# Hybrid attention, DeltaNet and gMLP trunk on eight cores: the last two products of the scan's chunk inverse, issued for both directions in turn

### What is the reference?

```python
def _gdn_chunk(q, k, v, g, beta, s0):
    ...
    A = jnp.where(strict, jnp.einsum('nbhid,nbhjd->nbhij', kb, kc) * decay, 0.0)
    Tinv = lax.linalg.triangular_solve(A + eye, jnp.broadcast_to(eye, A.shape), ...)
    u = Tinv @ vb
    w = Tinv @ (kb * jnp.exp(gc)[..., None])
    def step(S, xs):
        v_new = ui - wi @ S
        att = jnp.einsum('bhid,bhjd->bhij', qi, ki) * di
        o = (qi * jnp.exp(gi)[..., None]) @ S + att @ v_new
        S = S * jnp.exp(gl)[..., None] + jnp.einsum('bhcd,bhce->bhde', ki * jnp.exp(gl - gi)[..., None], v_new)
o_f, s_f = _gdn_chunk(gq, gk, gv, g[:, :, 0], beta[:, :, 0], s0[:, 0])
o_bw, s_b = _gdn_chunk(fl(gq), fl(gk), fl(gv), fl(g[:, :, 1]), fl(beta[:, :, 1]), s0[:, 1])
```

### Which lines change?

The generator of direction 0 gives up its last two pieces, and that of direction 1 issues HP and PHP of both directions, alternating between them product by product. Each of the two pieces now waits first for what both directions need. Only TensorE's program is touched; the products, their operands and the programs of the other engines stay.

```diff
             def g_inverse(l, s_, d):
...
-                w.wait_ge(*act_gdn.at(*("P", 4) + k))
+                if d == 0:
+                    yield True
+                    yield True
+                    return
+                for e in range(2):
+                    w.wait_ge(*act_gdn.at("P", 4, l, s_, e))
                 for h in range(4):
-                    x = pe.matmul(out=HI[d][T, h, :], lhsT=HG[d][N, h, :], rhs=P[N, h, :], start=True, stop=True)
-                x.then_inc(*pe_gdn.up(("HP",) + k))
-                yield True
-                w.wait_ge(*dve_gdn.at(*("HP",) + k))
+                    for e in range(2):
+                        x = pe.matmul(out=HI[e][TB[e], h, :], lhsT=HG[e][NB[e], h, :], rhs=Pm[s_ % 2][e][NB[e], h, :], start=True, stop=True)
+                        if h == 3:
+                            x.then_inc(*pe_gdn.up(("HP", l, s_, e)))
+                yield True
+                for e in range(2):
+                    w.wait_ge(*dve_gdn.at("HP", l, s_, e))
                 for h in range(4):
-                    pe.matmul(out=v4(BB[d])[T, h, T], lhsT=P[T, h, :], rhs=identf[T, T], start=True, stop=True)
-                    x = pe.matmul(out=v4(BB[d])[T, h, N], lhsT=P[T, h, :], rhs=HG[d][T, h, :], start=True, stop=True)
-                x.then_inc(*pe_gdn.up(("PHP",) + k))
+                    for e in range(2):
+                        pe.matmul(out=v4(BB[e])[TB[e], h, TB[e]], lhsT=Pm[s_ % 2][e][TB[e], h, :], rhs=identf[TB[e], TB[e]], start=True, stop=True)
+                    for e in range(2):
+                        x = pe.matmul(out=v4(BB[e])[TB[e], h, NB[e]], lhsT=Pm[s_ % 2][e][TB[e], h, :], rhs=HG[e][TB[e], h, :], start=True, stop=True)
+                        if h == 3:
+                            x.then_inc(*pe_gdn.up(("PHP", l, s_, e)))
                 yield True
```

### What does the profiler show before the change?

The page is one execution under the profiler, slowest core; times in us unless marked ns, Lnnn a source line. Parts: engine busy times, 40 slices in busy tenths (PEclk is TensorE's granted clock), DMA queues, the critical chain, the costliest instruction groups (busy, mean ns, idle before and its releaser), DMA issues.

```text
span 1504.9 us, 35026 instructions; the slowest of 8 cores (1493.0 to 1504.9 us)
## 1 busy us (share of the span) xinstructions
PE 1293.8 (86%) x13064; PEld 799.9 (53%) x13148; DVE 854.8 (57%) x1542; ACT 712.4 (47%) x1398; POOL 395.9 (26%) x512
## 2 busy tenths in 40 slices
PE   3767789988789997999977768999887999889998
PEld 3444333466368786544444443345654788764443
DVE  1358679153655665535653686952537566663556
ACT  2457877365334443422234778954643444442220
POOL 1124101042454453200001331002335544521000
PEclk9899899999989998999989988999998999999999
DMA  9920594641000004365407007027110000064562
GB/s 179 183 43 17 61 107 48 84 56 17 1 16 17 4 16 70 58 100 81 60 1 124 17 13 99 1 32 97 17 15 15 3 17 18 16 92 68 81 85 112
DMA packets 83029, 80.60 MB, mean 54 GB/s; under 512 B 7856, under 2 KB 75568, under 8 KB 82864
## 3 DMA queue, kind: packets, MB, share of 16 engines
q0 software_dynamic: 62656, 58.04, 29.0%
q1 hardware_dynamic: 20208, 20.31, 4.4%
HBM read 125.62 MB, written 10.75 MB: 91 GB/s over the span
## 4 chain that ended last, share of the span: by engine, by line
PE 61%; DVE 16%; issue 8%; ACT 6%; DMA 6%; POOL 2%; DVEq 0%; SPq 0%; ACTq 0%; POOLq 0%
PE pp L850 8%; PE pp L755 5%; PE pp L761 4%; PE pp L841 4%; DVE scr L1433 4%; PE pp L468 4%; PE pp L597 3%; PE pp L883 3%; PE ps L850 3%; DVE arena L1252 3%; DMA x<-xin 3%; PE pp L617 2%; DVE arena L1260 2%; DMA wm<-w_mod 2%; PE pp L649 2%
## 5 line engine op out<-in xcount | busy, mean ns | idle before, releaser
L1055 ACT ACTIVATE arena<-pp 128x1024 bf16<-128x1024 f32 x160 | 152.7, 1021 | 20.3 <-PE pp L550 19.9
L850 PE MATMUL pp<-hT,wr 128*128 128x512 bf16 x564 | 134.8, 379 | 0.6
L1252 DVE TENSOR_TENSOR arena<-pp,arena 128x512 f32<-128x512 f32 (+2 forms) x120 | 78.2, 652 | 89.8 <-ACT arena L1215 83.0
L1433 DVE RECIPROCAL scr<-ps 64x512 f32<-64x512 f32 x32 | 107.4, 3355 | 35.9 <-PE ps L570 33.0
L1778 POOL DMA_DIRECT2D wr<-w_in x32 | 28.5, 891 | 338.6 <-PE pp L841 74.2
L550 PE MATMUL pp<-arena 100*128 100x512 bf16 x320 | 99.5, 394 | 15.1 <-DVE brT L1252 7.1
L1215 ACT ACTIVATE arena<-pp 128x512 f32<-128x512 f32 x72 | 43.0, 597 | 142.6 <-PE pp L850 142.6
L570 PE MATMUL ps<-arena 128*128 128x512 bf16 x304 | 94.6, 388 | 2.1 <-ACT arena L1055 0.7
L850 PEld LDWEIGHTS pp<-hT,wr 128*128 128x128 bf16 x576 | 56.3, 98 | 67.5
L1263 DVE TENSOR_REDUCE arena<-scr 128x8 f32<-128x768 f32 (+2 forms) x68 | 50.4, 742 | 61.4 <-ACT scr L1090 56.1
L841 PE MATMUL pp<-brT,wr 128*128 128x512 bf16 x286 | 73.6, 379 | 3.5 <-DVE arena L1252 3.4
(11 more groups left out here) (353 smaller groups left out, 3079.1 us busy)
## 6 DMA issues: line engine op xcount, KB each, us to landing
wr<-w_in POOLq DMA_DIRECT2D x28, 1024.0 KB, 13.3
wm<-w_mod POOLq DMA_DIRECT2D x16, 512.0 KB, 5.9
wr<-w_br POOLq DMA_DIRECT2D x6, 1024.0 KB, 10.9
wr<-w_mod POOLq DMA_DIRECT2D x4, 1024.0 KB, 27.5
x<-xin SPq DMA_DIRECT2D x8, 512.0 KB, 27.8
wr<-w_o POOLq DMA_DIRECT2D x4, 1024.0 KB, 13.2
y<-x SPq DMA_DIRECT2D x8, 512.0 KB, 2.6
nckv<-arena SPq DMA_DIRECT2D x16, 128.0 KB, 1.7
```

Source lines behind the costliest of these rows:

```text
L850: x = pe.matmul(out=gl[:], lhsT=wgp[:, kc, (oc_ % 4) * 128:(oc_ % 4 + 1) * 128], rhs=hT[:, kc, hf * 512:(hf + 1) * 512], start=(kc == 0), ...
L1055: act.activation(out=PT[idx % 3], in_=SP2.tile("S", l, idx)[:], func=AF.Exp, scale=SC).then_inc(*act_attn.up(("PT", l, idx)))
L1252: return dve.tensor_tensor(out=out, in0=in0, in1=in1, op=op)
L1433: dve.reciprocal(out=rden[own], in_=po[ones]).then_inc(*dve_attn.up())
```

### How fast was the old version?

| | before |
|---|---|
| time, median of 3 runs (lowest to highest) | 1504.12 us (1502.07 to 1507.74) |
| profiled execution, its own time | 1506.5 us |
| its span, slowest core (core 4) | 1504.9 us |
| mean granted TensorE clock, core 4 | 0.959 of full speed |
| busy: TensorE / VectorE / ScalarE / GpSimd | 1293.8 / 854.8 / 712.4 / 395.9 us |
| chain that ended last, shares of the span | TensorE 61%, VectorE 16%, issue 8%, ScalarE 6%, DMA 6%, GpSimd 2% |
| L755 and L761 in that chain | 5% and 4% of the span |

### Faster or slower?

Run time went up by 1.5%.

The changed kernel is slower: 1527.24 us against 1505.13 us, medians of five runs each, and 1.0154 times the time before, 95% interval 1.0117 to 1.0192. One run of each kernel (1569.19 and 1605.66 us) was a slow one; the medians take in all five runs, the factor only the other four of each. The forecast was 1514.6 us, 10.5 us above 1504.12, with a range up to 1519, so the direction was right and the size about half of the 22.1 us measured.

The account below looks back on a forecast made before the run. Eviction latency at round ends was taken as the bound: 14 boundaries times 0.85 us of later opening is 12 us, cut to 10.5 us for waits that swallow a few, giving 1514.6 us, between 1505 and 1519.

Parts of the forecast that it names:

- the sum: Round boundaries: 14 times 0.85 us is 12 us; waits on VectorE and GpSimd may swallow a few, so 10.5 us.
- latency bounds the end of the round: End of each of 16 rounds: TensorE waits on short evictions between products, so latency, not TensorE's work, bounds that stretch.
- PHP starts near 511.45: Round end: PHP starts near 511.45 instead of 510.51, after both copies; first R eviction near 512.75 instead of 511.72.
- the way to the other side: Inside the round: waits absorb the later R, a third, say, of 1.2 us shorter issue in 16 rounds counts; 1498 us.

### Why the prediction had the direction right and the size wrong

The change issues the last two products of the chunk inverse, here called HP and PHP, for both directions in turn, and makes each of them wait for the copies of both directions. These joint waits at the end of each round of the scan are the main cause of the loss. Of the 20.0 us that 14 rounds gained in length, 13.1 remain when the gaps in TensorE are filled with needless matmuls, and are the later opening of each round; the other 6.9 us are TensorE running at 1.2 GHz after round ends in which it had too little to do. The joint waits were forecast; the second term was not in the sum.

- **Forecast: latency bounds the end of the round, not TensorE's work.** Held. With the alternation the last products together take some 1.2 us less of TensorE, and nothing of it came back as time: TensorE stood idle for 0.61, 1.09 and 0.78 us ahead of HP, of PHP and of the next round's transposes.
- **Forecast: PHP starts near 511.45, the first result of the inverse (R) is written near 512.75, and the next round's two transposes start near 513.45 and 514.05.** Held within 0.11 us. Set to the same clock, the trace of the changed kernel has 511.44, 512.64, 513.36 and 513.97. The transposes moved by 0.92 and 0.77 us, and a round with no clock drop grew from 22.24 to 23.18 us.
- **Forecast: the sum, 14 round boundaries times 0.85 us, 12 us, less a few that other waits swallow, 10.5 us.** This is the step that failed, and for the greater part by a term that it put at nothing without a reason: the sum took TensorE's clock as given. The time at half clock in these rounds rose from 15.8 to 44.1 us, since TensorE was busy 2.24 of the last 4 us of a round where it had been busy 3.47; with the gaps filled it fell to 13.6 us and the rounds got 6.9 us shorter. The smaller part is the size of the delay: 0.94 us in each of 14 rounds is 13.2 us, and next to nothing was swallowed on balance, as with the clock kept up the 14 rounds were 13.1 us longer than before.
- **Forecast, as the way to the other side: the shorter issue counts in part, and gives 1498 us.** It did not happen: what alternation saves cannot be had while PHP of the first direction waits for the second's copy. Not even beside the joint waits does it open a round earlier. With the same waits and the directions one after the other the first transpose starts 4.21 us after the copy of P begins, as with the alternation, and the shortest round is 23.20 us against 23.18. That kernel took 1538.16 us, 1.0231 times the time before, against 1.0154 with the alternation, and what differs is the clock: 68.0 us at half clock against 44.1.

The parts add up. With HP alone made joint the kernel took 1.0091 times the time before, with PHP alone 1.0056, and in the 14 rounds they cost 12.0 and 7.0 us, 19.0 of the 20.0 together. Each moves the opening by 0.48 us, 6.7 us in 14 rounds, but the joint HP brings 21 us more at half clock and the joint PHP 2.5: TensorE was busy 2.76 of the last 4 us in one, and 3.12 in the other. By these figures the clock is why equal delays had unequal prices; neither kernel was run with its gaps filled.

The Trainium skill, in its page "TensorE: Matmul & The Clock Gate", Part 1, says that a monitor sets TensorE's clock by how busy the engine has lately been, and names the two states 1.2 and 2.4 GHz. By that rule the added matmuls should raise the clock although nobody reads their result, and the traces agree: 44.1 us at half clock fell to 13.6.

Between the 20.0 us of the 14 rounds and 0.0154 times 1505 us, which is 23 us, lie some 3 us. The stretches outside the rounds do not hold them: on average of the cores they took 1164.1 us before and 1163.7 after. The time is that of the slowest core, and the cores of the changed kernel lie further apart, as the clock does not fall equally often on all: the slowest was 13.1 us above the mean of the eight in the profiled run, where it was 5.4 before, and 4.5 to 6.4 us above it in three further runs of the changed kernel. How much of the 3 us this spread makes is not settled.

### What carries over to other kernels?

Before two independent chains are merged into one issue sequence, look at what each product's eviction was covered by: if it was the other chain's product, pairing the products uncovers both evictions, and a faster issue of a latency-bound stretch gives nothing back. When a change makes TensorE idle in small pieces, price it twice, once as delay and once as the granted clock of the stretch that follows, which the page's mean clock hides (0.959 against 0.943 to 0.958 here). A kernel with useful independent work should put it in such gaps: here even needless matmuls gave back 6.9 of 20.0 us.

### What did the runs show of the hardware?

- No single idle time of TensorE at the changed kernel's round ends was longer than 1.12 us, and the clock still fell to 1.2 GHz at some of them. Counted on 8 cores over the 14 round ends that another round follows, from 4.5 us ahead of the first R to 3 us behind its start, it fell at 54 of 112. Before the change it fell at none of them and with the gaps filled at none; with PHP alone joint at 16, with HP alone joint at 52, and with the products in order at 98.
- With 3.12 of the last 4 us busy the rounds had 18.3 us at half clock, with 2.76 us 37.0 and with 2.24 us 44.1; with 4.00 us they had 13.6.
- Busy time alone does not order the cases: with the joint waits and the products in order TensorE was busy 2.55 of the last 4 us, more than the 2.24 of the changed kernel, and yet had 68.0 us at half clock against 44.1. It issued 55 records there against 63. Why is open.
- The drops do not come after each round end. On core 1 the identical ends at 507.80 and 531.00, both with 2.24 us busy in 4, were followed by a clock of 1.00 and of 0.72.
